# Time mixing of a fused block: chunk inverses from diagonal blocks of 8 steps with three joins, in place of blocks of 16 with two

## The chip, the core and the metric

One Trainium2 chip, one of its cores. The metric is the device time of one execution in microseconds (us). The kernel is one program with five instruction streams: TensorE (PE, with its weight loads shown apart as PEld), VectorE (DVE), ScalarE (ACT), GpSimd (POOL) and SyncE (SP, which issues most DMAs). Each stream runs in its written order, and semaphores tie them together.

## The reference, cut to what matters

The reference is a stack of three residual blocks on 512 tokens of width 1024 in float32. The change lies in the first of them, in the RWKV-7 time mixing: 8 heads of width 64, each with a state that is updated step by step.

```
def rwkv7_scan(r, decay, k, v, kk, a):
    def step(state, inp):
        r_t, w_t, k_t, v_t, kk_t, a_t = inp
        sa = jnp.einsum("bhvk,bhk->bhv", state, -kk_t)
        state = (state * w_t[:, :, None, :]
                 + sa[..., None] * (kk_t * a_t)[:, :, None, :]
                 + v_t[..., None] * k_t[:, :, None, :])
        y = jnp.einsum("bhvk,bhk->bhv", state, r_t)
        return state, y
    ...
    _, ys = lax.scan(step, s0, xs)
```

Beside it stand differential attention on the other half of the channels, a memory cross attention, three MLPs, a gated linear attention and a sliding window attention. Nothing in them changes.

## The kernel before, in words

The kernel does the scan in 8 chunks of 64 steps. Within a chunk the steps depend on each other through a strictly lower triangular 64x64 matrix, and the kernel needs the inverse of the identity minus that matrix, for 8 chunks of 8 heads. The heads go in four **pairs** (0 to 3). A pair's 16 matrices of 64x64 (2 heads by 8 chunks) fill one tile of 128x512, so each matrix step is 16 small matmuls on PE (in float32, each in two passes), one evacuation from PSUM by DVE or ACT, and the next step.

The names below are those of the tables `RW_PE`, `RW_ACT` and `RW_DVE` (lines 167 to 193), which write out the order of each engine by hand: `TT2.0.3` on PE is step TT2 of pair 0 into PSUM bank 3, and `TT2.0` on DVE is its evacuation. In the text, `TT2.0` is step TT2 of pair 0.

- `L` makes the lower triangular products. DVE masks them into `P` (the diagonal blocks of 16) and `O32`, `O64` (what joins blocks of 16 to 32, and of 32 to 64); `PT` is the transpose of P (a DVE transpose).
- `TT` begins as identity plus PT. `P2`, `PT2`, `P4`, `PT4`, `P8` are powers by squaring, each evacuated by ACT. `TT2`, `TT3`, `TT4` multiply TT by identity plus P2, P4 and P8; DVE adds each to TT.
- Two joins follow. For each, `T` is a DVE transpose of TT (`T4`, `T5`), `Z` (or `Z2`) is O32 (or O64) times TT, evacuated by ACT, and `TT5` (or `TT6`) is T times Z, added to TT by DVE.
- `X`, `G`, `W`, `N`, `MT` and `RT` use the inverse, `S1` to `S6` carry the state over the chunks, and `Y` is the output. `RBT`, `AKT`, `RKT` are other masked products; `tV`, `tA`, `tBd`, `tKd` are transposes on PE evacuated by ACT; `bonus`, `kk2`, `var`, `gate`, `cs` are elementwise parts.
- `fill.N` on PE is a piece of a 128x128 matmul group of another part of the model (12 matmuls of 256 columns, or from fill.32 on 6 of 512), put between the small steps; `ev.N` on DVE evacuates such a group, and `w.N` splits a weight block of 128x2048 into its high part (on ACT) and low part (on DVE).

Pairs 0 and 1 go interleaved, then pairs 2 and 3. Three rules add waits to the tables. A PE step waits for the evacuations of its operands (the table `after` in `rwkv_pe`). It also waits until whatever last stood in its PSUM bank has been read (`rw_users`; steps in `RW_QUAD` take a set of two banks). And because each engine keeps its order, an evacuation stands behind whatever the table puts ahead of it. Tiles are shared by slots (`SLOT`).

The constants, masks among them, are one DRAM array that SP loads into tile `cst` at the start (line 1378).

Of the kernel before, what the change touches and what calls it, by code (L numbers as in the profile page):

```python
# [125 lines left out]
for _name, _count, _chunks, _ring in STAGES:  # L126
# [47 lines left out]
    tKd.2.1 L.2.2 fill.35 tBd.2.1 fill.36 RBT.2.1 P2.2.1 PT2.2.0 RKT.2.1 AKT.2.2 TT2.2.0 P4.2.1 PT4.2.2 L.3.2 TT3.2.0 P8.2.1  # L174
    tA.2.2 fill.37 tBd.3.0 bonus.3.3 tA.3.0 fill.38 tKd.3.0 fill.39 TT4.2.0 P2.3.1 PT2.3.2 Z.2.0 RBT.3.2 P4.3.1 PT4.3.0 TT2.3.2
    TT5.2.1 P8.3.0 TT3.3.2 Z2.2.1 AKT.3.2 TT4.3.0 TT6.2.1 X.3.2 Z.3.0 X.2.1 RKT.3.2 TT5.3.0 fill.40 Z2.3.0 W.2.1 G.2.3 TT6.3.0
# [54 lines left out]
def program(nc, A, out):  # L231
# [4 lines left out]
    with ctx:  # L236
# [462 lines left out]
        def rwkv_act(act, hi, diff_square):  # L699
# [20 lines left out]
            for op, hp in RW_OPS["a"]:  # L720
# [2283 lines left out]
```

## Time and profile before

| | |
|---|---|
| three runs | 1935.71 us median, 1935.21 to 1937.95 |
| profiled execution, first to last instruction | 1937.4 us |
| PE busy / DVE / ACT / POOL, share of the span | 99% / 69% / 43% / 6% |
| granted TensorE clock, mean | 0.998 |
| stage of the time mixing, from the first `zw` to the last `gate` | about 206 to 388 us |

The profile marks PE as busy nearly all the time. A matmul's end is modelled there, so short pauses between matmuls partly vanish in "busy"; the start times of successive rows show them better. "issue" as the cause of an idle time means that the engine waited for nothing that the profile shows.

### The profile page before, as it was taken

What the parts mean: (1) busy time and instruction counts of PE and PEld (TensorE: products, weight loads), DVE (VectorE), ACT (ScalarE), POOL (GpSimd) and SP (SyncE); (2) the same over time, 40 slices, a digit from 0 to 9 for tenths busy, and PEclk for the clock granted to TensorE, in tenths of its full rate; (3) what the DMA queues carried; (4) which work ended last, traced back from release to release, by engine and by line L of the source; (5) the groups of instructions that cost most, each with busy time, mean ns of one, the idle gap of its engine ahead of it and who ended that gap; (6) DMA issues with size and microseconds to landing.
All of it is one profiled execution on the core that took longest, in us unless ns stands there. A gap on an engine that the chain in (4) does not pass through costs nothing.

```text
span 1937.4 us, 32713 instructions
## 1 busy us (share of the span) xinstructions
PE 1912.2 (99%) x14002; PEld 1646.6 (85%) x14002; DVE 1333.0 (69%) x1755; ACT 837.4 (43%) x1254; POOL 121.1 (6%) x130
## 2 busy tenths in 40 slices
PE   8999999999999999999999999999999999999998
PEld 6877898888788898887989889889987788898897
DVE  5576869576677777767545687767677768777665
ACT  4333744344354344344224443434444645344342
POOL 1055100000000000010000000000002300000000
PEclk9999999999999999999999999999999999999999
DMA  8221402237123233224220233323342113233231
GB/s 271 88 66 66 137 10 80 88 132 128 46 89 108 87 110 109 88 78 140 90 87 23 66 98 98 109 87 109 102 144 88 50 47 106 90 106 109 87 109 44
DMA packets 138831, 182.62 MB, mean 94 GB/s; under 512 B 4917, under 2 KB 103429, under 8 KB 138304
## 3 DMA queue, kind: packets, MB, share of 16 engines
q1 hardware_dynamic: 135392, 168.91, 26.9%
q0 software_dynamic: 3296, 11.63, 2.9%
q8 instruction: 111, 1.82, 0.4%
q14 instruction: 32, 0.26, 0.0%
HBM read 172.66 MB, written 7.34 MB: 93 GB/s over the span
## 4 chain that ended last, share of the span: by engine, by line
PE 94%; DVE 3%; ACT 1%; issue 1%; DMA 0%; SPq 0%; DVEq 0%; ACTq 0%
PE X L1597 20%; PE M L1509 19%; PE M L1510 19%; PE M L1511 19%; PE X L643 3%; PE M L1570 1%; PE M L1571 1%; PE M L1572 1%; PE M L1925 1%; PE X L1902 1%; PE X L1913 1%; PE X L1780 1%; PE X L1749 1%; DMA raw<-in_w_in_dram 0%; PE X L1511 0%
## 5 line engine op out<-in xcount | busy, mean ns | idle before, releaser
L1510 PE MATMUL M<-u,raw_lo 128*128 128x512 f32 x728 | 287.9, 396 | 0.0
L1509 PE MATMUL M<-u,w_hi 128*128 128x512 f32 x728 | 287.9, 395 | 0.0
L1511 PE MATMUL M<-u,w_hi 128*128 128x512 f32 x728 | 286.1, 393 | 0.0
L2021 ACT ACTIVATE w_hi<-raw 128x2048 fp32r<-128x2048 f32 x113 | 215.6, 1908 | 93.5 <-PE M L1511 47.9
L2076 ACT ACTIVATE us<-X 128x256 f32<-128x256 f32 x156 | 60.2, 386 | 426.9 <-PE X L1597 426.9
L2549 DVE TENSOR_TENSOR h<-h,M 128x512 f32<-128x512 f32 x184 | 123.7, 685 | 144.7 <-PE M L1511 144.6
L1597 PE MATMUL X<-t,w_hi 128*128 128x256 f32 x936 | 173.2, 282 | 0.0
L1511 PEld LDWEIGHTS M<-u,w_hi 128*128 128x128 f32 x728 | 137.6, 189 | 32.8
L1509 PEld LDWEIGHTS M<-u,w_hi 128*128 128x128 f32 x728 | 136.8, 188 | 30.8
L1510 PEld LDWEIGHTS M<-u,raw_lo 128*128 128x128 f32 x728 | 136.7, 188 | 29.8
L2399 DVE TENSOR_TENSOR raw_lo<-raw,w_hi 128x2048 fp32r<-128x2048 f32 x57 | 130.3, 2287 | 23.7 <-ACT w_hi L2021 23.7
L1597 PEld LDWEIGHTS X<-t,w_hi 128*128 128x128 f32 x936 | 146.4, 188 | 0.0
L2399 DVE TENSOR_TENSOR w_lo<-raw,w_hi 128x2048 fp32r<-128x2048 f32 x52 | 118.9, 2289 | 29.9 <-ACT w_hi L2021 29.9
L1597 PE MATMUL X<-t,w_lo 128*128 128x256 f32 x468 | 131.7, 281 | 0.0
L1597 PE MATMUL X<-f,wx 128*128 128x256 f32 x624 | 117.8, 282 | 0.0
L1597 PEld LDWEIGHTS X<-f,wx 128*128 128x128 f32 x624 | 98.6, 189 | 1.7
L2480 DVE TENSOR_TENSOR w_lo<-w_sum,w_hi 128x1024 fp32r<-128x1024 f32 x78 | 91.9, 1220 | 0.0
L1597 PEld LDWEIGHTS X<-t,w_lo 128*128 128x128 f32 x468 | 88.2, 188 | 0.0
L1597 PE MATMUL X<-f,raw_lo 128*128 128x256 f32 x312 | 87.9, 282 | 0.0
L1509 PE MATMUL M<-gx_hi,w_hi 128*128 128x512 f32 (+2 forms) x232 | 85.1, 367 | 1.0 <-DVE w_lo L2399 0.5
L1511 PE MATMUL M<-gx_lo,w_hi 128*128 128x512 f32 (+2 forms) x232 | 84.3, 363 | 0.0
L1510 PE MATMUL M<-gx_hi,w_lo 128*128 128x512 f32 (+2 forms) x232 | 84.3, 363 | 0.0
(525 smaller groups left out, 4542.2 us busy)
## 6 DMA issues: line engine op xcount, KB each, us to landing
raw<-in_w_up_dram SPq DMA_DIRECT2D x48, 1024.0 KB, 5.4
raw<-in_w_down_dram SPq DMA_DIRECT2D x48, 1024.0 KB, 5.0
raw<-in_w_in_dram SPq DMA_DIRECT2D x12, 1024.0 KB, 8.6
raw<-in_a_w_in_dram SPq DMA_DIRECT2D x12, 1024.0 KB, 5.3
h<-in_x_dram SPq DMA_DIRECT2D x16, 256.0 KB, 4.8
raw<-in_w_mk_dram SPq DMA_DIRECT2D x4, 1024.0 KB, 4.9
raw<-in_w_mv_dram SPq DMA_DIRECT2D x4, 1024.0 KB, 5.2
raw<-in_w_out_dram SPq DMA_DIRECT2D x4, 1024.0 KB, 5.1
```

Source lines behind the costliest of these rows:

```text
L643: last = mm(blk(bank, hh, cp, cpar), a_, b_, start=True, stop=True)
L1509: mm(dst, wh, xh, start=start, stop=False)
L1510: mm(dst, wl, xh, start=False, stop=False)
L1511: return mm(dst, wh, xl, start=False, stop=stop)
L1570: mm(o_, hi[:, kt, ts_], w_hi[:, n % 2, kt, cs], start=kt == 0, stop=False)
L1571: mm(o_, hi[:, kt, ts_], w_lo[:, n % 2, kt, cs], start=False, stop=False)
L1597: last = mm(region(r), (wl if p_ == 1 else wh)[:, m, :], xl if p_ == 2 else xh, start=name in ("P1", "P2", "P4", "P5") and m == 0 and p_ = ...
L2021: nc.scalar.activation(hi_of(n)[:, :, :], raw[:, n % 4], ACT.Copy).then_inc(S["w_hi_ready"], 1)
L2076: nc.scalar.activation(at_, region(r), ACT.Copy).then_inc(S["st_snap"], 1)
L2399: TTO(lo_of(n)[:, :, :], raw[:, n % 4], hi_of(n)[:, :, :].bitcast(f32), ALU.subtract).then_inc(S["w_lo_ready"], 1)
L2480: TTO(to_, from_, hi_.bitcast(f32), ALU.subtract).then_inc(S["st_lo"], 1)
L2549: TTO(h[:, 4 * b + c, :], h[:, 4 * b + c, :], acc(n + i, c), ALU.add).then_inc(S["acc_evac"], 1)
```

## The change

P now holds diagonal blocks of 8. The steps PT4 and P8 with their ACT evacuations go, and so does the use of P8 in TT4. A new mask `O16` holds what joins blocks of 8 to 16; it is the fourth masked copy that DVE makes in `L`, and it lives in tiles that are no longer read (`lora` for even pairs, a part of `p_rw` for odd ones). The first of three joins is new: `T3` (a DVE transpose after TT3), `Z1` = O16 times TT (evacuated by ACT), and TT4 = T times Z1. Two unused constants leave the constant array, and one mask of 64 columns joins it: 1925 columns become 1733. The three tables have a new order.

```
@@ constants @@
-    put("low16", (b < a) & (a // 16 == b // 16))
+    put("low8", (b < a) & (a // 8 == b // 8))
+    put("low16", (a // 16 == b // 16) & (a // 8 > b // 8))
@@ RW_PE, two places @@
-    TT5.2.1 P8.3.0 TT3.3.2 Z2.2.1 AKT.3.2 TT4.3.0 TT6.2.1 X.3.2 Z.3.0 X.2.1 RKT.3.2 TT5.3.0 fill.40 Z2.3.0 W.2.1 G.2.3 TT6.3.0
+    TT5.2.1 TT3.3.0 Z2.2.1 AKT.3.2 Z1.3.0 TT6.2.1 X.3.2 TT4.3.0 X.2.3 RKT.3.2 Z.3.0 fill.40 TT5.3.0 W.2.1 Z2.3.0 G.2.3 TT6.3.0
...
@@ rwkv_pe @@
-            mats = dict(..., PT2=("P", "PT"), PT4=("P2", "PT2"), TT2=("P2", "TT"), P4=("PT2", "P2"), TT3=("P4", "TT"),
-                        P8=("PT4", "P4"), TT4=("P8", "TT"), Z=("O32", "TT"), TT5=("T", "Z"), Z2=("O64", "TT"),
+            mats = dict(..., PT2=("P", "PT"), TT2=("P2", "TT"), P4=("PT2", "P2"), TT3=("P4", "TT"),
+                        Z1=("O16", "TT"), TT4=("T", "Z1"), Z=("O32", "TT"), TT5=("T", "Z"), Z2=("O64", "TT"),
...
-                         PT4=["a.PT2", "a.P2"], TT3=["a.P4", "d.TT2"], P8=["a.PT4", "a.P4"], TT4=["a.P8", "d.TT3"],
+                         TT3=["a.P4", "d.TT2"], Z1=["d.TT3"], TT4=["a.Z1", "d.T3"],
@@ rwkv_dve @@
-                    for name, m in (("P", "low16"), ("O32", "low32"), ("O64", "low64")):
+                    for name, m in (("P", "low8"), ("O32", "low32"), ("O64", "low64"), ("O16", "low16")):
...
-                elif op in ("T4", "T5"):
+                elif op in ("T3", "T4", "T5"):
```

DVE, pairs 0 and 1, from `bonus.1` on, before (`bon` is the bonus, `mt_2_93` and `mt_2_104` are TT of pair 0 and of pair 1, `mt_9` is RKT, `mt_3` is T):

```order
L895 TENSOR_TENSOR bon_114<-X,p_rw 128x512
L954 TENSOR_TENSOR mt_2_93<-X,mt_2_93 128x512
L2679 TENSOR_SCALAR rstd<-M,small 128x256
L2399 TENSOR_TENSOR w_lo<-raw,w_hi 128x2048 x2
L954 TENSOR_TENSOR mt_2_104<-X,mt_2_104 128x512
L952 TENSOR_TENSOR mt_9_100<-M,cst 128x512
L954 TENSOR_TENSOR mt_2_93<-X,mt_2_93 128x512
L954 TENSOR_TENSOR mt_2_104<-X,mt_2_104 128x512
```

and the same place after the change (line numbers are one higher):

```order
L896 TENSOR_TENSOR bon_114<-X,p_rw 128x512
L955 TENSOR_TENSOR mt_2_93<-X,mt_2_93 128x512
L2680 TENSOR_SCALAR rstd<-M,small 128x256
L2400 TENSOR_TENSOR w_lo<-raw,w_hi 128x2048
L955 TENSOR_TENSOR mt_2_104<-X,mt_2_104 128x512
L953 TENSOR_TENSOR mt_9_100<-M,cst 128x512
L955 TENSOR_TENSOR mt_2_93<-X,mt_2_93 128x512
L941 STREAM_TRANSPOSE mt_3_94<-mt_2_93 128x512
```

The second of the two weight splits (`w.6`) has moved down to a place behind `T4.1`, and the new transpose T3.0 stands behind TT3.0.

PE, pair 2, from `AKT.2` on, before (`mt_2_93` is TT, `mt_1_92` P2, `mt_3_94` PT2, `mt_0_91` P4, `mt_4_95` PT4; `M<-mt_2_104,mt_10_112` is `L.3`; `cst,mt_10_101` is `tA.2`):

```order
L637 MATMUL M<-mt_10_101,p_rw 64x64 x16
L643 MATMUL X<-mt_2_93,mt_1_92 64x64 x16
L643 MATMUL X<-mt_1_92,mt_3_94 64x64 x16
L643 MATMUL X<-mt_3_94,mt_1_92 64x64 x16
L637 MATMUL M<-mt_2_104,mt_10_112 64x64 x16
L643 MATMUL X<-mt_2_93,mt_0_91 64x64 x16
L643 MATMUL X<-mt_0_91,mt_4_95 64x64 x16
L630 MATMUL X<-cst,mt_10_101 128x128 x4
```

and after:

```order
L640 MATMUL M<-mt_10_101,p_rw 64x64 x16
L646 MATMUL X<-mt_2_93,mt_1_92 64x64 x16
L646 MATMUL X<-mt_1_92,mt_3_94 64x64 x16
L640 MATMUL M<-mt_2_104,mt_10_112 64x64 x16
L646 MATMUL X<-mt_2_93,mt_0_91 64x64 x16
L633 MATMUL X<-cst,mt_10_101 128x128 x4
```

PT4.2 between P4.2 and L.3, and P8.2 behind TT3.2, are gone; nothing has taken their place.

PE, pairs 2 and 3, from `Z.2` on, with the semaphores that a step waits for, before (`p_rw_68,mt1_2_104` is RBT.3, `mt1_1_103,mt1_3_105` is P4.3, `mt1_3_105,mt1_1_103` PT4.3, `mt1_2_104,mt1_1_103` TT2.3):

```order
L643 MATMUL X<-mt0_2_93,mt0_5_96 64x64 [waits rw_dve]
L643 MATMUL X<-mt0_2_93,mt0_5_96 64x64 x15
L637 MATMUL M<-p_rw_68,mt1_2_104 64x64 x16
L643 MATMUL X<-mt1_1_103,mt1_3_105 64x64 [waits rw_act]
L643 MATMUL X<-mt1_1_103,mt1_3_105 64x64 x15
L643 MATMUL X<-mt1_3_105,mt1_1_103 64x64 [waits rw_act]
L643 MATMUL X<-mt1_3_105,mt1_1_103 64x64 x15
L643 MATMUL X<-mt1_2_104,mt1_1_103 64x64 [waits rw_dve]
```

and after:

```order
L646 MATMUL X<-mt0_2_93,mt0_5_96 64x64 [waits rw_dve]
L646 MATMUL X<-mt0_2_93,mt0_5_96 64x64 x15
L640 MATMUL M<-p_rw_68,mt1_2_104 64x64 x16
L646 MATMUL X<-mt1_1_103,mt1_3_105 64x64 [waits rw_act,rw_dve]
L646 MATMUL X<-mt1_1_103,mt1_3_105 64x64 x15
L646 MATMUL X<-mt1_2_104,mt1_1_103 64x64 x16
```

P4.3 now stands in bank 3 (`P4.3.3`, before `P4.3.1`), where `bonus.3` stood, and so it has a wait for DVE; DVE reads `bonus.3` behind its work on `RBT.3`.

## Rows read from the trace of the kernel before

**Rows 1.** Busy time by stretch: PE, PEld, DVE, ACT, POOL, clock, DMA share, GB/s.

```profile
245.00:280.00 35.00, 34.03 (x1206) 33.09 (x1202) 20.07 (x28) 16.94 (x30) 1.08 (x2) 1.00 0.04 12
280.00:317.00 37.00, 35.51 (x554) 28.84 (x553) 32.03 (x60) 17.47 (x29) 2.17 (x4) 1.00 0.22 73
317.00:360.00 43.00, 41.41 (x1263) 38.21 (x1265) 28.17 (x43) 15.54 (x25) 0.00 (x0) 1.00 0.16 53
```

**Rows 2.** Timeline of PE around 320: start us, us, instruction, count.

```profile
320.50 2.99 PE L643 MATMUL X<-mt,mt 64*64 64x64 f32 x96
323.63 0.69 PE L637 MATMUL M<-mt,mt 64*64 64x64 f32 x32
```

**Rows 3.** Timeline of PE, 255 to 355: the rows behind a pause (in brackets).

```profile
257.41 1.79 PE L643 MATMUL X<-mt,mt 64*64 64x64 f32 x55 [0.25 <-issue]
261.41 0.86 PE L643 MATMUL X<-mt,mt 64*64 64x64 f32 x23 [0.52 <-issue]
...
343.74 1.61 PE L643 MATMUL X<-mt,mt 64*64 64x64 f32 x49 [1.09 <-issue]
347.40 0.80 PE L643 MATMUL X<-mt,mt 64*64 64x64 f32 x20 [0.18 <-issue]
351.41 0.51 PE L637 MATMUL M<-p_rw 64*64 64x64 f32 x18 [0.18 <-issue]
```

**Rows 4.** Groups on DVE, 206 to 390: busy us, mean ns | idle before.

```profile
L940 DVE STREAM_TRANSPOSE mt<-mt 128x512 f32<-128x512 f32 x8 | 5.6, 705 | 0.1
L932 DVE TENSOR_TENSOR mt<-M,cst 128x512 f32<-128x512 f32 x9 | 5.6, 680 | 0.0
```

**Rows 5.** The group of ACT's evacuations, 206 to 390.

```profile
L701 ACT ACTIVATE mt<-X 128x512 f32<-128x512 f32 x45 | 26.2, 597 | 48.8 <-PE X L643 36.1 <-PE X L675 12.3
```

**Rows 6.** Timeline of DVE, 236 to 257.

```profile
236.66 1.88 DVE L932 TENSOR_TENSOR mt<-X,cst 128x512 f32<-128x512 f32 x3
...
243.70 0.69 DVE L950 TENSOR_TENSOR mt<-mt,cst 128x512 f32<-128x512 f32 x1 [0.15 <-PE M L637]
244.31 0.69 DVE L952 TENSOR_TENSOR mt<-M,cst 128x512 f32<-128x512 f32 x1
...
251.02 4.48 DVE L2399 TENSOR_TENSOR w_lo<-raw,w_hi 128x2048 fp32r<-128x2048 f32 x2
```

**Rows 7.** Timeline of PE, 243 to 248: the start of `RBT.1`.

```profile
245.21 0.27 PE L637 MATMUL M<-p_rw,mt 64*64 64x64 f32 x2
```

**Rows 8.** Timeline of DVE, 314 to 331.

```profile
314.91 1.88 DVE L932 TENSOR_TENSOR mt<-M,cst 128x512 f32<-128x512 f32 x3
316.82 0.71 DVE L937 STREAM_TRANSPOSE mt<-mt 128x512 f32<-128x512 f32 x1
...
322.89 0.68 DVE L952 TENSOR_TENSOR mt<-M,cst 128x512 f32<-128x512 f32 x1
...
326.03 1.88 DVE L932 TENSOR_TENSOR mt<-M,cst 128x512 f32<-128x512 f32 x3
```

**Rows 9.** Timeline of DVE, 337 to 340: the first of `RBT.3`, and `bonus.3`.

```profile
337.71 0.69 DVE L950 TENSOR_TENSOR mt<-mt,cst 128x512 f32<-128x512 f32 x1 [0.69 <-PE M L637]
...
338.92 0.68 DVE L895 TENSOR_TENSOR bon<-X,p_rw 128x512 f32<-128x512 f32 x1
```

**Rows 10.** Timeline of PE from 337: `P4.3`, `PT4.3`, `TT2.3`, `TT5.2`, `P8.3`, part of `TT3.3`.

```profile
337.46 5.18 PE L643 MATMUL X<-mt,mt 64*64 64x64 f32 x172
```

**Rows 11.** Timeline of PE, 264 to 268: a PE transpose between 64x64 products.

```profile
266.18 0.60 PE L630 MATMUL X<-cst,mt 128*128 128x128 f32 x4
266.71 1.15 PE L643 MATMUL X<-mt,mt 64*64 64x64 f32 x32
```

**Rows 12.** The page, DMA queues: code (packets, MB, share).

```profile
q8 instruction: 111, 1.82, 0.4%
```

**Rows 13.** DMA issues: the constants, KB, us to landing.

```profile
cst<-in_consts_dram SPq DMA_DIRECT2D x1, 962.5 KB, 12.6
```

**Rows 14.** Timeline of PE, 28 to 29: the first reader of the constants.

```profile
28.30 1.02 PE L1579 MATMUL X<-nt,cst 128*128 128x512 f32 x2
```

More of the change, by code:

```diff
@@ L168 @@
     kk2.1.0 tV.0.1 fill.16 fill.17 tKd.0.2 tBd.0.0 bonus.0.3 tV.1.2 fill.18 kk2.2.1 tKd.1.4 fill.19 fill.20 L.0.1 L.1.2 fill.21
-    tA.0.0 fill.22 bonus.1.2 fill.23 tBd.1.1 RBT.0.2 PT2.0.3 P2.0.1 RBT.1.2 P2.1.3 PT2.1.0 PT4.0.1 TT2.0.2 P4.0.0 PT4.1.3
-    TT2.1.1 P8.0.0 P4.1.2 RKT.0.2 TT3.0.3 P8.1.2 TT3.1.0 TT4.0.1 RKT.1.1 TT4.1.0 Z.0.1 AKT.0.1 Z.1.0 TT5.0.1 fill.24 tA.1.0
+    tA.0.0 fill.22 bonus.1.2 fill.23 tBd.1.1 RBT.0.2 PT2.0.3 P2.0.1 RBT.1.2 P2.1.3 PT2.1.0 TT2.0.2 P4.0.1 TT2.1.3
+    P4.1.0 RKT.0.2 TT3.0.1 RKT.1.1 TT3.1.0 Z1.0.1 AKT.0.2 Z1.1.0 TT4.0.1 fill.24 TT4.1.0 Z.0.1 tA.1.3 Z.1.0 TT5.0.1
     Z2.0.1 X.0.2 TT5.1.3 AKT.1.2 TT6.0.1 Z2.1.2 X.1.3 G.0.1 TT6.1.0 W.0.2 N.0.2 W.1.0 G.1.1 MT.0.1 MT.1.2 N.1.0 S1.0.2 fill.25
@@ L173 @@
     Y.1.0 var.0.2 var.1.3 fill.28 tV.2.2 fill.29 fill.30 bonus.2.2 fill.31 gate.0.3 gate.1.0 fill.32 tV.3.1 fill.33 fill.34
[L174 to L176 removed]
+    tKd.2.1 L.2.2 fill.35 tBd.2.1 fill.36 RBT.2.1 P2.2.1 PT2.2.0 RKT.2.1 AKT.2.2 TT2.2.0 P4.2.1 L.3.2 TT3.2.0
+    tA.2.2 fill.37 tBd.3.1 Z1.2.0 bonus.3.3 tA.3.1 fill.38 TT4.2.0 tKd.3.1 fill.39 P2.3.1 PT2.3.2 Z.2.0 RBT.3.2 P4.3.3 TT2.3.2
+    TT5.2.1 TT3.3.0 Z2.2.1 AKT.3.2 Z1.3.0 TT6.2.1 X.3.2 TT4.3.0 X.2.3 RKT.3.2 Z.3.0 fill.40 TT5.3.0 W.2.1 Z2.3.0 G.2.3 TT6.3.0
     MT.2.2 N.2.1 G.3.0 W.3.1 S1.2.2 N.3.2 S2.2.0 MT.3.1 fill.41 S1.3.0 S3.2.1 RT.3.1 S2.3.0 S4.2.1 fill.42 S5.2.0 S3.3.1 RT.2.1
@@ L186 @@
     kk2.1 w.4 kk.1 B.0 ev.8 rk.1 A.0 beta.1 K.1 bonus.0 A.1 B.1 ev.9 R.0 L.0 L.1 Bd.1 PT.0 kk2.2 R.1 PT.1 RBT.0 RBT.1 bonus.1
-    TT2.0 ev.10 w.5 w.6 TT2.1 RKT.0 TT3.0 TT3.1 TT4.0 RKT.1 T4.0 TT4.1 T4.1 TT5.0 AKT.0 T5.0 TT5.1 AKT.1 T5.1 TT6.0 kk.2 ev.11
+    TT2.0 ev.10 w.5 TT2.1 RKT.0 TT3.0 T3.0 RKT.1 TT3.1 T3.1 TT4.0 AKT.0 T4.0 TT4.1 T4.1 w.6 TT5.0 T5.0 TT5.1 AKT.1 T5.1 TT6.0 kk.2 ev.11
     TT6.1 yd.0 MT.0 S1.0 MT.1 S1.1 S2.0 S2.1 S3.0 RT.0 S4.0 RT.1 S3.1 yd.1 yd.2 S5.0 S4.1 S5.1 S6.0 S6.1 w.7 kk2.3 t.2 ev.12
@@ L190 @@
     K.2 ev.15 B.2 kmod.3 Kd.2 ev.16 R.2 yc.1 bonus.2 Bd.2 L.2 PT.2 gate.1 RBT.2 A.3 B.3 K.3 RKT.2 Kd.3 rk.3 AKT.2 TT2.2 ev.17
-    Bd.3 TT3.2 L.3 R.3 w.8 PT.3 TT4.2 T4.2 ev.18 ev.19 RBT.3 bonus.3 TT2.3 yr.0 TT5.2 T5.2 TT3.3 AKT.3 TT4.3 TT6.2 T4.3 TT5.3
-    RKT.3 T5.3 TT6.3 MT.2 S1.2 MT.3 S2.2 S1.3 S3.2 S2.3 RT.3 S4.2 S5.2 S3.3 RT.2 S6.2 S4.3 w.9 ev.20 S5.3 S6.3 var.2 yb.2 yc.2
+    Bd.3 L.3 TT3.2 T3.2 R.3 w.8 PT.3 TT4.2 T4.2 ev.18 ev.19 RBT.3 bonus.3 TT2.3 yr.0 TT5.2 T5.2 TT3.3 T3.3 AKT.3 TT6.2 TT4.3 T4.3 RKT.3
+    TT5.3 T5.3 TT6.3 MT.2 S1.2 MT.3 S2.2 S1.3 S3.2 S2.3 RT.3 S4.2 S5.2 S3.3 RT.2 S6.2 S4.3 w.9 ev.20 S5.3 S6.3 var.2 yb.2 yc.2
     ev.21 yr.1 gate.2 ev.22 var.3 yr.2 yb.3 ev.23 yc.3 gate.3 yr.3 w.10""".split()
@@ L529, in sl @@
                 return rw_sig[name == "a"][hp % 2]
+            if name == "O16":
+                return (lora, p_rw[:, 12, :])[hp % 2]
             return mt[hp % 2][SLOT[name]]
@@ L803, in rwkv_act @@
                     mm_done(op, hp)
-                    for x in dict(P2=("tBd",), PT2=("tKd",), X=("L", "tA"), P8=("TT2",)).get(op, ()):
+                    for x in dict(P2=("tBd",), PT2=("tKd",), X=("L", "tA")).get(op, ()):
                         mm_done(x, hp)
-                    if op == "PT4":
-                        dve("RBT", hp)
-                    go(sl("Z" if op == "Z2" else op, hp)[:], rw_bank(op, hp)[:], ACT.Copy)
+                    go(sl("Z" if op in ("Z1", "Z2") else op, hp)[:], rw_bank(op, hp)[:], ACT.Copy)
         def rwkv_dve(dve, lo, fill_out):
```

16 lines of the change are left out of this document (8 added, 8 removed).

## The prediction

> **What bounds the kernel now.** I read the table of busy times first: PE is busy for 99% of the span and the clock is full, so the sum of PE's work sets the time, unless a wait opens. Then the stage of the change by stretches [rows 1]. In the two stretches that hold the removed steps, 245 to 280 and 317 to 360, PE lacks only 0.97 and 1.59 us, although its work there is 64x64 matmuls in long runs. Between them, 280 to 317, DVE is busy for 32.0 of 37 us; there the time mixing of pairs 2 and 3 is prepared, and PE is kept busy by fills. So the reader is to see two limits: PE issues without a break where the inverses are made, and DVE has hardly any slack just before and inside the second half.
>
> Last I looked at what PE's few breaks are. Five rows stand behind a pause that nothing released ("issue"): 0.25 and 0.52 us in the first half, 1.09, 0.18 and 0.18 in the second [rows 3]. The true pause is about 0.2 longer each, since the last matmul's modelled end covers that much, so I count 1.2 and 2.1 us.
>
> **What is removed.** PE loses PT4 and P8 and gains Z1: two steps go and one comes, for four pairs. In the trace 96 matmul records, which are three such steps, run for 2.99 us [rows 2]; less the tail of 0.2 of the last one, a step is 0.92 us. (172 records in 5.18 us in the second half give 0.93 a step [rows 10].) Net 4 steps, 3.7 us of PE, half of it in each half of the stage. ACT loses four evacuations of 0.60 [rows 5], worth nothing by themselves: ACT is busy for less than half of either stretch [rows 1].
>
> **What is added.** DVE gets a fourth mask in each `L`, 0.60 each by the spacing of three in 1.88 us [rows 6, 8], and a transpose T3 per pair, 0.7 each [rows 4]: 5.2 us in all, 2.6 per half. The chain of one pair also grows by a link: TT4 waited for P8, which ran beside TT3; now TT3, Z1 and TT4 follow each other with an evacuation between (0.7 on DVE, 0.66 on ACT with the hand-over of 0.06 that stands between the DVE row ending at 323.57 and the PE row starting at 323.63 [rows 2, 8]). I walked each half through step by step with these durations, starting every step at the later of "engine free" and "operands and bank ready". What opened:
>
> First half. DVE reaches RBT.0 later by two masks, 1.2, less the 0.15 that it idled there: its reading ends at 245.95 in place of 245.0 [rows 6], and RBT.1, which takes over that bank pair and started at 245.2 [rows 7], waits 0.7. The weight split w.6 (2.24 us, half of the 4.48 [rows 6]) leaves its place ahead of TT2.1, where it held up DVE without holding PE, and lands behind T4.1, ahead of TT5.0. DVE gets TT4.1 at about 261.4; add, transpose, split and TT5.0's add end at 265.7, while PE has done Z.0, tA.1, Z.1 and TT5.0 by 265.0: Z2.0 waits 0.7. Z1.1 waits 0.2 for TT3.1's reading. One more visit to 128x128 matmuls between 64x64 ones (fill.24 and tA.1 now stand apart) costs 0.3, an estimate between 0 and the 0.53 between the start of a PE transpose and that of the next product [rows 11]. Sum: two steps -1.84, the two pauses -1.2 as long as they don't return, waits +1.9: **-1.1**.
>
> Second half. PT.2 ends 0.6 later (317.53 before [rows 8]), so P2.2 waits 0.3. With PT4.2 gone PE comes to L.3 at 322.8, but the bank pair of L.3 is read by DVE for AKT.2 until 323.57, and 0.6 later now because of the mask [rows 8]: a wait of 1.3 net of what was there. Here the removed step buys nothing. Z1.2 needs TT3.2 from DVE, which stands behind four masks of L.3 (it stood ahead of three [rows 8]): DVE has it at 329.0, PE is there at 328.3, +0.7. Two more visits to 128x128 matmuls, +0.6. Then P4.3: it now takes bank 3, which bonus.3 held. DVE reads bonus.3 only behind the two operations of RBT.3, 1.9 us from the first row's start to the end [rows 9], and those can't begin before PE has done RBT.3, the very step ahead of P4.3. PE waits 1.9. Before, P4.3 followed at once, in an unbroken run [rows 10]. Sum: steps -1.84, pauses -2.1, waits +4.8: **+0.9**.
>
> The skill speaks of this place. The Trainium skill's page "Perfetto Trace Analysis", section "Optimizing Tensor Performance", says that independent matmul groups should rotate through PSUM banks so that one group's evacuation overlaps the next group's matmuls. P4.3 in bank 3 breaks that, and P4.3 in its old bank kept it. By the rule the sum with a free bank would be 1.9 lower; the unbroken run in the trace of before agrees.
>
> Costed at nothing: the O16 tiles are last read by zw and za at the stage's start, near 206, and L writes them from 236 on [rows 6]. The low part that w.6 makes is first used by fill.28, which stands behind Y.1 and so well inside the stretch from 280 on, while the split ends near 265; if that cover were gone, it would cost its 2.24 us once. The constants shrink from 1925 to 1733 columns, 10% of 962.5 KB that land 12.6 us after the issue [rows 13]; their first reader starts at 28.3 [rows 14], some 8 us after the landing, so 0, at most 1.3 gained. The stage ends later or earlier as a whole: behind it PE runs without waits, so the difference goes through to the end unchanged.
>
> **The unknown size: the pauses.** The walk has no pauses in it, and I can't say what makes them. Both bounds: they all return, +3.3, or none does, 0. The new waits lie in the same runs, and whatever PE's issue lacks can be caught up in them, so I take the value of one small pause, +0.2 [rows 3]. The Trainium skill's page "Runtime: NRT & Kernel Launch", section "Instruction fetch mechanics", says that an engine's code is streamed in blocks of 16 KiB and that crossing a block is mostly hidden. The trace has such a queue, 1.82 MB in 111 packets [rows 12]; whether these pauses belong to it no row tells. If they did, the rule would make them 0, against 3.3 by the rows of before.
>
> **Sum.** -1.1 + 0.9 + 0.2 = 0.0, and rounding of the terms leaves -0.1 us. The profiled execution has 1937.4 us from first to last instruction, 1.7 above the median of the runs (1935.71) and inside their spread, so I add the difference to the median: **1935.6 us**.
>
> **Rivals.**
> 1. *The removed steps count in full.* The waits above fall away because DVE keeps up (for instance if PE reaches the second half later than I have it, so that the masks are already done), and the pauses stay as they are: -3.7, 1932.0 us. For it: PE shows almost no wait on DVE now. Against it: P4.3's wait holds whatever DVE's lead is, as RBT.3 itself comes directly ahead; with it alone -1.8, 1933.9.
> 2. *Slower: the pauses return in full beside the new waits.* Place: the runs of 64x64 steps of both halves. Price: 3.3 for 0.2 in the sum, +3.0, 1938.7 us. It decides from the point where the rows behind "issue" in the changed trace add up to more than 1 us. For it: the runs of PE are as long as before, the steps the same. Against: several runs are now cut by waits.
> 3. *Slower still: the longer chain.* If the extra link (0.7 + 0.66 + 0.92 = 2.3 us) is exposed for each pair in place of lying beside the other pair's steps, four times 2.3 less the 3.7 gives +5.5, 1941.2. Against it: the walk finds other steps to fill in nearly everywhere, since the two pairs alternate.
> 4. *The change does not shorten PE.* If Z1 and the wait rows made PE as long as before, 0: then the count of PE's 64x64 products would not fall from 60 steps to 56. The tables exclude it; chance 0.
>
> **How the numbers follow.** My forecast, new waits eating the removed work: 0.62, with its own range of 1933.7 to 1937.4 (waits and excursions a third smaller or larger). Rival 1: 0.17, between 1932.0 and 1933.9. Rival 2: 0.15. Rival 3: 0.06. The range for 8 in 10 leaves out rival 3, the far end of rival 1 and the outer half of rival 2: 1932.6 to 1938.4. A measurement of this kernel can tell a difference of about 0.2%, 3.9 us. Faster than that (under 1931.8) takes rival 1 and a part of the pauses gone too: 0.09. Slower (over 1939.6) takes rival 3 or the far side of rival 2: 0.09. Within: 0.82.
>
> **What would show it.** Right: P4.3 stands behind a gap of about 1.9 us on PE that DVE's bonus.3 ends; L.3 behind one of about 1.3 that AKT.2's mask ends; RBT.1, Z2.0 and Z1.2 behind 0.7 each; PE has 128 matmul records fewer (4 steps of 32); the stage ends within 2 us of where it did. Wrong: no gap ahead of P4.3, or "issue" pauses of more than 1 us in all, or a stage that is more than 3 us shorter or longer.

## The result, and the profile after

The changed kernel takes 1941.57 us (median of 8 runs, 1939.83 to 1943.12); the kernel before, beside it on the same chip, 1937.05 (8 runs, 1935.21 to 1938.42). The ratio is 1.0025, with a 95% interval of 1.0016 to 1.0034: slower by 4.5 us, between 3.1 and 6.6. The forecast was no change.

The first view is the busy time by stretch in the changed kernel, in the columns of [rows 1].

```profile
245.00:280.00 35.00, 32.58 (x1181) 31.59 (x1178) 22.08 (x31) 16.46 (x28) 1.08 (x2) 1.00 0.04 12
280.00:317.00 37.00, 34.53 (x515) 27.95 (x507) 31.01 (x58) 16.40 (x28) 2.17 (x4) 1.00 0.20 66
317.00:360.00 43.00, 38.80 (x1096) 34.85 (x1096) 29.85 (x45) 15.13 (x25) 0.00 (x0) 1.00 0.17 58
```

TensorE (PE) was idle for 0.97, 1.49 and 1.59 us in these stretches; now it is idle for 2.42, 2.47 and 4.20. The page counts 13874 matmuls on PE in place of 14002, the 128 fewer that four steps of 32 make. So PE has less work and takes longer over it.

The stage itself is read free of the program's start by its own first and last rows. Timeline of PE, the first row of `zw.0` and that of `gate.3` with the fill behind it, in the kernel before, and then in the changed one:

```profile
206.00 0.69 PE L612 MATMUL X<-p_rw,lora 64*128 64x512 f32 x1
...
384.55 1.02 PE L619 MATMUL X<-p_rw,g_up 128*128 128x512 f32 x2
```

```profile
204.62 0.69 PE L615 MATMUL X<-p_rw,lora 64*128 64x512 f32 x1
...
386.33 1.02 PE L622 MATMUL X<-p_rw,g_up 128*128 128x512 f32 x2
```

178.55 us have become 181.71. (From here on the stage is given from the end of `zw.0` to the end of `gate.3` by the trace's semaphore events, 0.1 less: 178.44 and 181.62.) The changed execution even entered the stage 1.4 us earlier, which is chance: in the seventeen profiles of this study `zw.0` ends anywhere between 204.9 and 208.6. Behind `gate.3` the two have 1551.8 and 1551.7 us to go. So the two profiled executions differ by 1.7 us as a whole, but the stage by 3.2; the 4.5 is the difference of the medians.

What PE waited for there, 204 to 392: engine, line, releaser, then us in total, times, longest. First the kernel before, then the changed one.

```profile
PE X L643 <- issue: 2.0, 4, 1.1
PE M L656 <- issue: 0.9, 1, 0.9
PE X L630 <- DVE nt L882: 0.5, 1, 0.5
PE M L660 <- issue: 0.4, 2, 0.3
PE X L619 <- DVE mt L968: 0.3, 1, 0.3
PE M L637 <- issue: 0.2, 1, 0.2
PE X L647 <- DVE mt L959: 0.2, 1, 0.2
```

```profile
PE X L646 <- DVE bon L896: 2.0, 1, 2.0
PE X L664 <- issue: 1.5, 1, 1.5
PE X L646 <- DVE mt L955: 1.4, 2, 0.8
PE X L633 <- DVE nt L883: 1.3, 2, 0.8
PE X L646 <- issue: 1.1, 2, 0.9
PE M L640 <- DVE mt L953: 1.1, 1, 1.1
PE X L640 <- issue: 0.5, 1, 0.5
PE X L646 <- DVE mt L938: 0.5, 1, 0.5
PE M L663 <- issue: 0.4, 1, 0.4
PE M L1720 <- issue: 0.4, 1, 0.4
PE X L622 <- DVE mt L969: 0.3, 1, 0.3
```

Waits for VectorE (DVE) grew from 1.0 to 6.6 us, +5.6. Pauses with no releaser ("issue") were 3.5 and are 3.9. The stage less both is 173.9 before and 171.1 after: in this pair PE's own work fell by 2.8 us, as forecast (four steps at -3.7, three changes to 128x128 matmuls at +0.9). So -2.8 + 5.6 + 0.4 = +3.2. The waits are these rows of PE, at the starts of `tBd.1`, `Z2.0`, `P2.2`, `L.3`, `Z1.2` and `P4.3`, with the pauses of the first half among them:

```profile
242.00 0.66 PE L633 MATMUL X<-cst,mt 128*128 128x128 f32 x4 [0.81 <-DVE nt L883]
...
246.07 5.52 PE L646 MATMUL X<-mt,mt 64*64 64x64 f32 x182 [0.25 <-issue]
...
253.73 0.62 PE L640 MATMUL X<-p_rw 64*64 64x64 f32 x25 [0.51 <-issue]
...
257.73 0.97 PE L646 MATMUL X<-mt,p_rw 64*64 64x64 f32 x25 [0.87 <-issue]
...
266.71 1.15 PE L646 MATMUL X<-mt,mt 64*64 64x64 f32 x32 [0.80 <-DVE mt L955]
...
318.89 1.99 PE L646 MATMUL X<-mt,mt 64*64 64x64 f32 x61 [0.49 <-DVE mt L938]
...
324.84 0.69 PE L640 MATMUL M<-mt,mt 64*64 64x64 f32 x32 [1.07 <-DVE mt L953]
...
329.62 1.15 PE L646 MATMUL X<-mt,lora 64*64 64x64 f32 x32 [0.62 <-DVE mt L955]
...
342.14 2.02 PE L646 MATMUL X<-mt,mt 64*64 64x64 f32 x62 [2.03 <-DVE bon L896]
```

The bracket is the idle time by modelled ends; from one matmul's start to the next the gap is 0.2 to 0.3 longer. [Rows 10] show `P4.3` to `TT5.2` in one unbroken run; the last row above is what became of its start.

### The profile page after: what moved, and what is told of

The parts are those of the page before. It is cut to its first block, busy times and chain, and to the rows that moved or that the text cites. A ratio compares the mean times of both kernels' runs of the same rounds, so it can differ in the third digit from the quotient of the medians.

```text
span 1939.1 us, 32461 instructions
## 1 busy us (share of the span) xinstructions
PE 1909.2 (98%) x13874; PEld 1643.3 (85%) x13874; DVE 1338.2 (69%) x1763; ACT 836.2 (43%) x1250; POOL 121.0 (6%) x130
## 4 chain that ended last, share of the span: by engine, by line
PE 93%; DVE 4%; ACT 1%; issue 1%; DMA 0%; DVEq 0%; ACTq 0%
PE X L1598 20%; PE M L1510 19%; PE M L1511 19%; PE M L1512 19%; PE X L646 2%; PE M L1571 1%; PE M L1572 1%; PE M L1573 1%; PE M L1926 1%; PE X L1903 1%; PE X L1914 1%; PE X L1781 1%; DVE w_lo L2400 1%; PE X L1750 1%; PE X L1512 0%
```

## The experiments

Theories: **A**, what is lost is PE waiting for DVE at places that the new order made, and each can be repaired by a bank or a move; **B**, the longer chain of a pair sets the time, and a repaired wait turns up elsewhere; **C**, the "issue" pauses, which may be the delivery of code, take back what is won. All times below are against the kernel before in the same set (its median 1936.2 to 1937.4). An interval is about 1.7 us to either side, so the traces carry as much of a verdict as the times.

| run | median us | ratio (95%) | stage us | waits for DVE | issue |
|---|---|---|---|---|---|
| before | 1937.05 | 1 | 178.44 | 1.0 | 3.5 |
| changed | 1941.57 | 1.0025 (1.0016 to 1.0034) | 181.62 | 6.6 | 3.9 |
| e1 P4.3's bank | 1939.25 | 1.0013 (1.0004 to 1.0022) | 179.86 | 5.1 | 2.9 |
| e2 first half | 1940.76 | 1.0022 (1.0013 to 1.0031) | 181.41 | 6.2 | 2.9 |
| e3 L.3 | 1940.29 | 1.0020 (1.0012 to 1.0029) | 181.00 | 5.4 | 3.5 |
| e4 all three | 1937.44 | 1.0004 (0.9995 to 1.0013) | 178.22 | 3.5 | 2.7 |
| e5 before again | 1937.72 | 1.0000 (0.9991 to 1.0009) | 178.36 | 1.0 | 3.3 |
| e6 before, short table | 1937.19 | 0.9999 (0.9990 to 1.0007) | 176.57 | 1.0 | 2.4 |
| e7 changed, long table | 1942.52 | 1.0025 (1.0015 to 1.0035) | 183.23 | 6.6 | 3.4 |
| e8 e4 and fill 24 | 1937.61 | 0.9999 (0.9990 to 1.0008) | 177.04 | 3.2 | 1.9 |
| e9 four moves more | 1937.62 | 1.0006 (0.9997 to 1.0015) | 177.77 | 3.3 | 3.0 |
| e10 e9 and fill 25 | 1937.00 | 1.0003 (0.9994 to 1.0012) | 177.39 | 5.2 | 1.3 |
| e11 three masks | 1939.11 | 1.0014 (1.0005 to 1.0023) | 180.32 | 4.7 | 2.5 |
| e12 before, fill 25 | 1937.65 | 1.0007 (0.9998 to 1.0016) | 178.47 | 2.6 | 2.9 |
| e13 P8 short | 1934.65 | 0.9989 (0.9980 to 0.9998) | 174.05 | 1.4 | 1.9 |
| e14 P8 twice | 1941.25 | 1.0023 (1.0014 to 1.0032) | 182.06 | 0.8 | 4.2 |
| e15 e8, fill 25, RBT.3 | 1937.09 | 1.0001 (0.9993 to 1.0010) | 177.74 | 4.6 | 1.4 |

The stage and the last two columns are from each run's one profile; the latter are sums of rows like those above.

**e1.** `P4.3` out of the bank of `bonus.3`, the products behind it swapped between banks 0 and 1:

```diff
- RBT.3.2 P4.3.3 TT2.3.2 TT5.2.1 TT3.3.0 Z2.2.1 ... TT6.3.0
+ RBT.3.2 P4.3.1 TT2.3.2 TT5.2.0 TT3.3.1 Z2.2.0 ... TT6.3.1
```

> The changed kernel with one edit: P4.3 goes into PSUM bank 1 (free since P2.3 was copied out) and no longer into bank 3, where it waits for VectorE to read bonus.3; the products behind it change places between banks 0 and 1. Theory A (what was lost is TensorE waiting for VectorE at places that the new order made): the 2.3 us gap ahead of P4.3 goes, some 0.2 to 0.6 of it comes back at TT2.3, and the stage from zw.0 to gate.3 falls from 181.6 to about 179.8 us, the time by 1.5 to 2.0. Theory B (the longer chain of head pair 3 sets the end of the stage, whatever the banks): the wait turns up again at TT3.3, Z1.3 or TT4.3, and the time falls by less than 0.5. Theory C (code delivery holds TensorE): issue pauses of 1 us and more appear between P4.3 and TT6.3, and the time falls by 0.5 to 1.

Measured: 1.7 us less than the changed kernel by the medians (2.8 over the kernel before in place of 4.5), 2.3 by the ratios; stage -1.76. The wait for `bonus.3` is gone; 0.5 came back at `TT2.3`, which waits for `RBT.3` to be read:

```profile
340.08 4.22 PE L646 MATMUL X<-mt,mt 64*64 64x64 f32 x125 [0.50 <-DVE mt L953]
```

Theory A, in its numbers.

**e2.** Two moves on DVE:

```diff
- R.0 L.0 L.1 Bd.1 PT.0 kk2.2 R.1
+ R.0 L.0 Bd.1 kk2.2 L.1 PT.0 R.1
- TT3.1 T3.1 TT4.0 AKT.0 T4.0 TT4.1 T4.1 w.6 TT5.0
+ TT3.1 T3.1 w.6 TT4.0 AKT.0 T4.0 TT4.1 T4.1 TT5.0
```

> The changed kernel with two moves on VectorE, none on TensorE: Bd.1 and kk2.2 go ahead of L.1's four masks (tBd.1 takes the bank that kk2.2 is read from), and w.6 goes from ahead of TT5.0 to ahead of TT4.0, where VectorE stands idle for 2.9 us. Theory A: the gap ahead of tBd.1 falls from 1.20 to under 0.3 us and the one ahead of Z2.0 from 1.07 to under 0.4; the first half is 1.2 to 1.8 us shorter, and so is the time. Theory B (chains of head pairs 0 and 1 are the bound): the gaps go to TT4.0 or Z1.1 and the time falls by under 0.5. Theory C: the two gaps go and issue pauses in 245 to 265 us grow from 2.4 to 3.5 us; the time falls by 0.3 to 0.8.

Measured: `tBd.1` ends 1.05 us earlier in the stage and its wait is gone; 0.47 of it came back at `RBT.1`, the first row here. The wait ahead of `Z2.0` stayed as it was, though w.6 no longer stood in its way:

```profile
244.94 0.69 PE L640 MATMUL M<-p_rw,mt 64*64 64x64 f32 x32 [0.47 <-DVE mt L953]
265.39 1.15 PE L646 MATMUL X<-mt,mt 64*64 64x64 f32 x32 [0.79 <-DVE mt L955]
```

So half of A's expectation failed, and with it the reason that I gave for `Z2.0`: w.6 was not what held it. `TT5.0` stands directly ahead of `Z2.0` on PE, and `Z2.0` needs DVE's answer to it. In the kernel before, fill 24 and `tA.1` ran in between. Up to `TT6.1` the profile took 67.45 us, 0.6 to 1.7 less than the four with the changed order there (68.04 to 69.13); the time moved by less than can be told.

**e3.** `tA.2` ahead of `L.3`, and on DVE `TT3.2` ahead of `L.3`'s masks:

```diff
- P4.2.1 L.3.2 TT3.2.0 tA.2.2 fill.37 tBd.3.1
+ P4.2.1 tA.2.2 L.3.2 TT3.2.0 fill.37 tBd.3.1
- Bd.3 L.3 TT3.2 T3.2 R.3
+ Bd.3 TT3.2 T3.2 L.3 R.3
```

> The changed kernel with head pair 3's L eased: tA.2 goes ahead of L.3 on TensorE, fill 37 behind TT3.2, and on VectorE TT3.2 and T3.2 go ahead of L.3's four masks. Theory A: the gap of 1.34 us ahead of L.3 falls to about 0.7, the one of 1.00 ahead of Z1.2 goes; the second half is 1.3 to 1.7 us shorter at Z1.2, of which the later PT.3 may take back up to 0.7 at P2.3; the time falls by 0.6 to 1.7. Theory B: VectorE, which is busy without a break from 317 to 333 us, sets the end: TT4.2 or P2.3 waits for as much as was gained, and the time is the same within 0.3.

Measured: from `S6.1` to `Z1.2` 37.76 us in place of 38.83; the wait ahead of `Z1.2` is gone and the one ahead of `L.3` went from 1.1 to 0.5. Nothing was lost at `P2.3`. Theory A, 1.1 us of it.

**e4.** The three together.

> The edits of the three kernels beside it together. Theory A: the gains add up to 3.3 to 5.3 us (1.5 to 2.0, 1.2 to 1.8, 0.6 to 1.7), the stage takes 176.5 to 178.5 us in place of 181.6 (178.4 in the kernel before), and the time comes to 1936 to 1938, the kernel before's or a little under it. Theory B: the sum is under 1.5 us, and the kernel stays slower than before. Theory C: about 2 to 3 us, with issue pauses of over 5 us in the stage in place of 3.9.

Measured: 1.0 us over the kernel before, unclear by its interval, and the stage 178.22, 3.4 us under the changed kernel's. The sum of A is there. Theory B falls: the chain of each pair has the same links as in the changed kernel.

**e5, e6, e7.** The kernel before again; its table of constants in the new size; the changed kernel with the old size (`("sel0", 128), ("sel1", 64)` put back in the list).

> The kernel before once more, unchanged, for a second profile of it: its profiled execution took 1939.3 us where its median is 1936.4. If the extra 2.9 us lie ahead of the time mixing (theory S, the start), zw.0 ends at 204.2 or so in place of 207.14 us and the stage from zw.0 to gate.3 is 178.4 again within 0.3. If they lie in the stage (theory C, code delivery differs from execution to execution), zw.0 stays near 206 to 207 and the stage comes to about 176.

> The kernel before with the changed kernel's table of constants alone (1733 columns in place of 1925, with the masks at their new places; low8 is there and read by nobody). Theory S (the 1.2 us that the changed kernel loses outside the time mixing come from the table: its load is the first large one and shifts the loads behind it): slower by 0.8 to 1.6 us, zw.0 that much later. Theory N (they are jitter of the profiled executions): the same within 0.5 us, or 0.3 faster since 96 KB less are loaded.

> The changed kernel with a table of 1925 columns again (sel0 and the first half of sel1 back at their places, read by nobody). Theory S: 0.8 to 1.6 us faster than the changed kernel, that is 2.9 to 3.7 us over the kernel before. Theory N: 4.5 us over the kernel before, as the changed kernel.

Theory S falls: neither table moves the time, and the start's length varies by itself. What these runs show besides is how much the stage of one program varies: 178.44 and 178.36, and 176.57 with the same instructions on PE (pauses of 2.4 in place of 3.5). And in e7 the clock fell. Busy times of e7, columns as in [rows 1]:

```profile
341.00:342.00 1.00, 0.00 (x0) 0.00 (x0) 1.00 (x3) 0.00 (x0) 0.00 (x0) 1.00 1.06 414
342.00:343.00 1.00, 0.50 (x16) 0.51 (x18) 0.44 (x1) 0.00 (x0) 0.00 (x0) 1.00 0.29 109
343.00:344.00 1.00, 1.00 (x37) 1.00 (x34) 0.00 (x0) 0.31 (x1) 0.00 (x0) 0.87 0.06 16
344.00:345.00 1.00, 1.00 (x25) 1.00 (x24) 0.00 (x0) 0.81 (x2) 0.00 (x0) 0.50 0.00 0
345.00:346.00 1.00, 1.00 (x24) 1.00 (x22) 0.78 (x2) 0.00 (x0) 0.00 (x0) 0.50 0.00 0
346.00:347.00 1.00, 1.00 (x25) 1.00 (x23) 0.58 (x2) 0.00 (x0) 0.00 (x0) 0.50 0.00 0
```

PE stood still ahead of `P4.3`, and a microsecond after it began again the granted clock went to half, 1.2 GHz, for some 3.4 us. From `P4.3` to `TT6.3` e7 needs 19.16 us, 1.2 more than e2's profile, which has the same products at full clock and the same one pause there, of 0.53 us at `Z.3` (17.94).

**e8.** e4 with the long table, and `Z2.0` covered:

```diff
- TT4.0.1 fill.24 TT4.1.0 Z.0.1 tA.1.3 Z.1.0 TT5.0.1 Z2.0.1
+ TT4.0.1 TT4.1.0 Z.0.1 tA.1.3 Z.1.0 TT5.0.1 fill.24 Z2.0.1
```

> The kernel with all three repairs, and two edits more: the table of 1925 columns as in the kernel beside it, and fill 24 moved from between TT4.0 and TT4.1 to between TT5.0 and Z2.0. The wait of 1.07 us ahead of Z2.0 stayed when w.6 was moved away, so it is the round trip TT5.0, VectorE, Z2.0 with nothing in between; the kernel before had fill 24 and tA.1 there. Theory A: the gap ahead of Z2.0 goes, 0 to 0.3 us come back ahead of TT4.1 and Z.0, and the stage falls from 178.2 to 177.2 to 177.6 us. With theory S the time is then 0.7 to 1.5 us under the kernel before's; with theory N 0 to 0.3 over it.

Measured: the wait ahead of `Z2.0` is gone, 0.5 opens behind `TT4.1`, the stage is 177.04, and the time is the kernel before's (1937.61 against 1937.42). The corrected reason for `Z2.0` holds.

**e9, e10, e15.** More cover, on e8's order with the changed kernel's table: e9 has the first four moves (`tA.1` goes ahead of `Z.0` on ACT too), e10 all five, e15 the third and the fifth.

```diff
- P2.0.1 RBT.1.2 P2.1.3 PT2.1.0
+ P2.0.1 P2.1.3 RBT.1.2 PT2.1.0
- TT4.1.0 Z.0.1 tA.1.3 Z.1.0
+ TT4.1.0 tA.1.3 Z.0.1 Z.1.0
- Z.2.0 RBT.3.2 P4.3.1
+ RBT.3.2 Z.2.0 P4.3.1
- yc.1 bonus.2 Bd.2 L.2 PT.2
+ yc.1 Bd.2 L.2 PT.2 bonus.2
- MT.1.2 N.1.0 S1.0.2 fill.25
+ MT.1.2 fill.25 N.1.0 S1.0.2
```

> The kernel of the last set (all repairs, fill 24 ahead of Z2.0) with the changed kernel's table of constants and four moves more, each at a wait of 0.5 us that its trace still shows: P2.1 ahead of RBT.1, tA.1 ahead of Z.0 (on ScalarE too), L.2 with PT.2 ahead of bonus.2 on VectorE, RBT.3 ahead of Z.2. Theory A (what the method costs here is VectorE's answer standing uncovered): each wait goes, the stage falls from 177.0 by 1.2 to 2.0 us to 175.0 to 175.8, and the time lies 1.0 to 2.0 under the kernel before's. Theory C (code delivery takes up what is won): issue pauses of TensorE in the stage grow from 1.9 to about 3.5 us, and the time is within 0.8 of the kernel before's.

> The kernel beside it with fill 25 (16 matmuls of 128x128) moved from behind S1.0 to ahead of N.1, where the trace shows an issue pause of 1.3 to 1.6 us behind some 80 instructions without a longer matmul. Theory C (TensorE runs out of code in long runs of 64x64 matmuls, and a stretch of longer ones lets the delivery catch up): the pause falls below 0.4, of which S1.1 and S2.0, which lose the cover of fill 25, take 0.3 to 0.8 back; the time is 0.4 to 1.2 lower than that of the kernel beside it. Theory D (the pause belongs to N.1 itself, its reads or its first accumulating matmul): it stays, and S1.1 waits besides: 0.3 to 0.8 slower than the kernel beside it.

> The kernel with all repairs and fill 24 ahead of Z2.0 (177.04 us of stage), with the changed kernel's table, fill 25 ahead of N.1 and RBT.3 ahead of Z.2. Theory A: stage 176.2 to 176.8 us, the time 0.3 to 1.5 under the kernel before's. Theory C: issue pauses or S1.1's wait for VectorE take it, stage 177.0 to 177.8, and the time the kernel before's within 0.8.

A failed in e9: the four waits of 0.5 went, but 0.2 opened ahead of `Z.1`, and two new ones came, for `bonus.1` and `bonus.2`, which still hold banks that `TT2.0` and `RBT.2` take over. What PE waited for in e9 and in e10:

```profile
PE X L640 <- DVE bon L896: 1.2, 1, 1.2
PE X L664 <- issue: 1.2, 1, 1.2
PE X L646 <- DVE bon L896: 1.1, 1, 1.1
```

```profile
PE X L650 <- DVE mt L960: 1.8, 1, 1.8
PE X L640 <- DVE bon L896: 1.2, 1, 1.2
PE X L646 <- DVE bon L896: 1.1, 1, 1.1
PE X L646 <- issue: 0.5, 2, 0.3
```

In e10 fill 25 (12 matmuls of 256 columns in the trace, not the 16 that the expectation names) takes away the pause at `N.1` (L664), as C has it, but `S1.1` (L650) now waits 1.8 us for DVE, so that the stage gains 0.4 us and the time no more than can be told. e15 leaves out the two moves that harmed; its stage is 0.7 longer than e8's, and its time lies 0.2 us over the kernel before's. No version here beats both kernels.

**e11.** The changed kernel without the fourth mask:

```diff
- for name, m in (("P", "low8"), ("O32", "low32"), ("O64", "low64"), ("O16", "low16")):
+ for name, m in (("P", "low8"), ("O32", "low32"), ("O64", "low64")):
```

> The changed kernel without the fourth mask product of each L: O16 is never written, so Z1 multiplies what lay in its place before. It prices the fourth mask alone. Theory A: kk2.2 is read 1.2 us earlier and the gap ahead of tBd.1 falls from 1.20 to about 0.4; L.2 and L.3 end 0.6 earlier, so the gaps ahead of P2.2 (0.73) and Z1.2 (1.00) fall by 0.6 each, while those ahead of L.3, Z2.0 and P4.3 stay; 1.5 to 2.2 us faster than the changed kernel. Theory B (VectorE's load has nothing to do with it): under 0.5.

Measured: `tBd.1` 1.03 us earlier, the waits ahead of `P2.2` and `Z1.2` gone from the list, those ahead of `L.3`, `Z2.0` and `P4.3` still there; 1.6 us less by the medians, 2.1 by the ratios. As A expected: the masks show in the waits for DVE ahead of `tBd.1`, `P2.2` and `Z1.2`, 4.7 us in all where there were 6.6. Here too the clock fell behind `P4.3` (0.89 on the mean from 335 to 350): from there to `TT6.3` 18.24 us, where the changed kernel's and e3's profiles, like this one without a pause there, have 17.1 and 17.4.

**e12.** The kernel before with e10's move of fill 25.

> The kernel before with the same one move of fill 25 ahead of N.1; its trace shows issue pauses of 0.2 to 0.9 us among MT and N of head pairs 0 and 1. Theory C: they go, 0.3 to 0.6 comes back at S1.1 and S2.0; within 0.5 of the kernel before, faster rather than slower. Theory D: 0.3 to 0.8 slower. It also says how much of the last kernels' gain the old method could have had.

Measured: no gain, `S1.1` waits 1.8 us here too, and 2.9 us of pauses stay. In the old order the pause stands inside `MT.1` (0.7 here), ahead of fill 25's new place, so the move could not reach it.

**e13, e14.** The kernel before with `P8` cut to one block in sixteen (the rest of that factor is left out), and with every `P8` issued twice:

```diff
- for hh in range(2):
-     for cp in range(4):
-         for cpar in range(2):
+ for hh in (range(1, 2) if st == "P8" else range(2)):
+     for cp in (range(3, 4) if st == "P8" else range(4)):
+         for cpar in (range(1, 2) if st == "P8" else range(2)):
```

```diff
- for hh in range(2):
+ for hh in (0, 1, 0, 1) if st == "P8" else (0, 1):
```

> The kernel before with P8 cut to one of its sixteen blocks in each of the four head pairs (the last factor of each inverse is left out but for that block); order, banks and the work of VectorE and ScalarE stay. TensorE is relieved of 4 x 15/16 x 0.92 = 3.45 us. Theory F (a removed step counts in full where nothing else is added): stage 174.7 to 175.3 us in place of 178.4, the time 3.0 to 3.8 lower. Theory C (code delivery: pauses come back wherever products stand close): TensorE's issue pauses rise, and the time falls by 1.5 to 2.5. Theory W (the answers of VectorE and ScalarE, so far hidden behind P8, stand open): new waits ahead of TT3 and TT4 of 0.3 to 0.8 each, and the time falls by 0 to 1.5.

> The kernel before with every P8 issued twice in place (the same product into the same bank, 4 x 0.92 = 3.7 us more of TensorE and 128 instructions more). Theory F: 3.7 us slower, plus or minus 0.5. Theory C: 4.5 to 6 slower, since the added instructions bring pauses of their own. Theory W: 2 to 3 slower, since the added products lie partly in waits that are there.

Measured: 2.2 us faster (0.4 to 3.9) and 4.4 slower (2.7 to 6.2). By the times F and C can't be told apart. The stage less waits and pauses can: 170.8, 173.9 and 177.1 us for e13, before and e14: 3.2 us for 3.45 of work removed, and 3.2 for 3.7 added. So PE's time for a step is worth nearly its busy time, removed or added. These figures leave waits out; of W's new waits one came in e13, 0.6 ahead of `TT3.1`, and the waits for DVE are 1.4 us in all where they were 1.0, so W falls. The pauses vary beside it, 1.9, 3.5 and 4.2.

## Why the prediction was wrong

By its steps, first half, second half and what lies between, each against the change in the stage's milestones:

**The steps removed: right, if not to the size.** Four of them, 128 matmuls, and with the visits to 128x128 matmuls a net -2.8 us in the two profiles; e13 shows that such time is given back. More profiles say less: the stage less waits and pauses is 173.8 on the mean of before, e5 and e6 and 171.9 on that of the changed kernel and e1 to e4, -1.9.

**The second half: right in mechanism, a little small.** `P4.3` waits for `bonus.3` (forecast 1.9, the row says 2.03), `L.3` for `AKT.2` (1.3; the gap from start to start is 1.28), `Z1.2` for `TT3.2` (0.7; 0.62), `P2.2` for `PT.2` (0.3; 0.49). From `S6.1` to `TT6.3` it is +1.3 us in the two profiles compared, against +0.9. The Trainium skill's page "Perfetto Trace Analysis", section "Optimizing Tensor Performance", asks for independent matmul groups to rotate through the banks. The trace of e1 agrees: with `P4.3` in a free bank the stage is 1.76 us shorter. What was missing is the price of that wait in some executions: of the five profiles that have it (the changed kernel's, e2, e3, e7, e11) two show the clock fall behind it; the twelve without it show no such fall in the stage. The second half's pauses, forecast to go (-2.1), did go in this profile. Over all profiles that share this half's code (the changed kernel's, e2, e7; before, e5, e6, e12) the mean is +2.1, with e7's fall in it.

**The first half failed, and in it the step "the two pauses -1.2 as long as they don't return".** They returned, larger: 0.25, 0.51 and 0.87 us where 0.25 and 0.52 had been [rows 3], at other products. Forecast -1.1 up to `TT6.1`, measured +1.3. Rival 2 named this: its mark, more than 1 us behind "issue" in the changed trace, was passed with 3.9. From start to start the three take 2.3 us where the two took 1.2: +1.1 in place of -1.2, nearly the whole of the 2.4 by which this half was missed. The error was to treat a pause as a property of the product that it stands at and to let it go with that product, as if nothing would stand in its place.

The traces show what it is tied to. Count PE's instructions from the first on, weight loads, matmuls and semaphore instructions in order of start: all 84 pauses without a releaser in the stages of the seventeen profiles stand at number 193 or 194 past a multiple of 256. And each ends 1.2 to 1.6 us behind the end of a 16 KB packet of the code queue q8, while the 93 waits for DVE end anywhere from 0.2 to 18 us behind one. The queue has a packet for every 256 of these instructions: 111 before [rows 12]; in the changed kernel, and in e14, by their pages of the profile:

```profile
q8 instruction: 110, 1.80, 0.4%
```

```profile
q8 instruction: 112, 1.84, 0.4%
```

So at a pause PE stands at the border between two blocks of its code, until shortly after a block has landed. No run changed the delivery itself; that it is the cause rests on these two regularities and on e10. Taking out 256 instructions takes away one border of 31 in the stage and moves the others to other products. At most borders nothing shows: 84 of 516 have a pause. In the trace of before, an unbroken run of 64x64 products goes through a block in 3.7 us, and between 247 and 288 the packets land 3.9 us apart on the mean (3.5 to 4.4). A wait or longer matmuls between two borders make up for the difference, as fill 25 does in e10 and, as far as one can tell, the waits for DVE do in the second half. At a given order the places recur (before and e5 both have pauses in `TT3.1`, `Z.0`, `MT.1`, `TT3.3`, `TT6.2` and `N.3`), but the size differs from execution to execution: the same code up to `TT6.1` took 67.84, 67.71, 66.44 and 66.32 us in four executions of the old order (before, e5, e6, e12), and 69.13, 68.04, 68.45 and 68.07 in four of the new (the changed kernel's, e1, e3, e7). The two sets differ by 1.3 on the mean, so the result doesn't hang on one draw.

**One wait was missed: `tBd.1`, +1.0.** I followed the two late masks to `RBT.0` and `RBT.1`, but not to `kk2.2`, which DVE reads right behind them out of the bank that `tBd.1` takes. Since PE then stood at `tBd.1`, the 0.7 that I had given `RBT.1` was already covered and never came (where e2 takes the wait at `tBd.1` away, `RBT.1` waits 0.47). e2 and e11 each take that wait away by a different edit.

**`Z2.0`: right size, wrong reason** (0.7 forecast, 0.80 in the row); e2 and e8 put the reason right.

**Between the halves, forecast nothing, +0.8.** The pause at `N.1` is 1.5 (0.9 before, at `MT.1`), and one of 0.4 came inside fill 26. The means of three profiles with the old order there (before, e5, e6) and four with the new (the changed kernel's, e1, e3, e7) are 15.9 and 17.3 us from `TT6.1` to `S6.1`: +1.4. With e13 and e14, which have the old order there behind fewer and more instructions and took 16.8 and 17.3, the old mean is 16.3 and the difference +1.0. The order of PE and of DVE in this part was not changed, only which of its products the borders fall on. It is the same step that failed, outside the runs that I had looked at.

These means, +1.3, +1.4 (or +1.0) and +2.1, add up to 4.8 us (or 4.4); the medians of the times say 4.5.

**The base was low.** The forecast of 1935.6 starts from the median of three runs, 1935.71; eight runs gave 1937.05. So of the 6.0 us between forecast and measured time 1.3 are the base and 4.6 the change. Its remark that the profiled execution lies 1.7 above the median compares that execution's span with timed runs; in every run on record the time is 1.8 to 2.0 us above the span. The sum doesn't use it.

**Rival 3 gave nearly the measured time (1941.2) for a reason that falls**: e4 and e8 keep the longer chain and lose nothing that can be told against the kernel before. Rival 1 fails as the waits came.

The prediction left open whether the pauses belong to the code queue, and said that by the rule they would then be 0. They do belong to it, and they are not 0. The Trainium skill's page "Runtime: NRT & Kernel Launch", section "Instruction fetch mechanics", calls the crossing of a code block mostly hidden. The traces agree by count, 432 of 516 crossings show no pause of 0.15 us or more, but the rest cost 1.3 to 4.2 us in a stage of 178. What stays open is why the same border has a pause in one execution and none or a smaller one in the next.

## What to carry to other kernels

When steps are taken out of an engine's hand-ordered run, they also take away the cover of other engines' answers: follow every operation that got later, not only to its readers but to whoever takes over the bank behind it, here `kk2.2` to `tBd.1` and `bonus.3` to `P4.3`. A pause with no releaser need not belong to the instruction it precedes: count instructions between such pauses, and if the count is a multiple of one number (256 here) the pause will come back at whatever product the border falls on, so it is not a saving. Its size differs between executions; take several profiles of one program before giving it a price. A method with less work can be had at the old time or better only when the order is made anew: here 3.7 us of steps removed bought nothing until fill 24, a bank and two masks' neighbours were moved, and then just paid for the 5.2 us that DVE had taken on.

## What the runs showed of the hardware

In long runs of 64x64 matmuls PE paused at borders of 256 of its own instructions, 0.15 to 1.6 us at 84 of 516 borders, each time until 1.2 to 1.6 us after a 16 KB packet of code had landed. A wait of 2.03 us of PE ahead of a run of 64x64 matmuls was followed, in two of five profiles, by a granted clock of 0.50 for about 3.4 us, so that its price was 2.0 us in three executions and about 3 in two. The length of the start varies by 3.7 us between executions of nearly the same program (`zw.0` ends at 204.9 to 208.6), and the pauses of one stage with the same PE instructions by 1.1 (2.4 to 3.5): for a change of a few microseconds, one profile compared with another says less than the stage cut into parts and averaged over the profiles that share the part.
